# Sums of squares behind the first GLU pair, and the prompt's token rows requested ahead of the first key panel

## The chip, the cores and the metric

The kernel runs on the 8 cores of one Trainium2 chip, cores 0 to 3 on one die and 4 to 7 on the other. Each core runs the same program on its own data. The metric is the device time in microseconds (us) of the slowest core; lower is better.

## The reference

One inference step of a decoder layer with two parallel branches, in float32: 512 new prompt tokens, and 8 sequences with 4 sample tokens each, at a width of 1024. What matters here is the beginning of the layer:

```python
hn = rmsnorm(x, mix_g)
z = hn @ w_in
q, k, v, o, ig, fg, glu_v, glu_g, g_a, g_b = jnp.split(z, IN_SPLITS, axis=-1)
lf_t = jax.nn.log_sigmoid(fg + b_if[N_HEADS:])      # forget gates, one per head and token
u = glu_v * jax.nn.sigmoid(glu_g)
uc, conv_buf_new = causal_dwconv(u, conv_buf, conv_w, conv_b)
```

`rmsnorm` divides each token's row by the root of its mean square. Then follow a matrix-memory attention over `q`, `k`, `v` with cumulated gates (`lf`), a depthwise convolution over 31 positions of `u`, the merging of both branches, and a gated feed-forward part. The outputs are the new hidden states and the new states of memory and convolutions.

## The kernel before

Each core owns 64 of the 512 prompt tokens, one sample sequence (4 tokens), and one half of a head's values. For the gated branch and the feed-forward part it works on its own tokens and those that the convolutions look back to (`GT` = 100 columns). For the keys, one block of values and the gates it works on all tokens (`TK` = 516 columns).

**Weights** come as panels of 1,024 KB (128 partitions x 2,048 float32), in the order `PANELS`: 8 GLU panels, 5 key panels (`k`; its first 128 columns are the block of values; the last panel is half), 4 for `q`, and so on. They land in a ring of 8 places. SyncE issues all these loads from one queue, in order: `load(panel)` (L460) waits, from the ninth panel on, until the panel eight places earlier has been used. Key panel 0 is the ninth, so its load waits for the end of the first GLU pair. Other loads are interleaved at fixed places of the loop (L479 to L489): `xt` (all tokens, transposed, 2,064 KB) ahead of the last GLU panel, `pk1` (403 KB of small vectors and convolution weights) ahead of key panel 1, `xn` (the prompt's token rows, 2,048 KB) and `pk2` (611 KB) ahead of key panel 2.

**TensorE** works through a list written by hand, whose order is also the list `JOBS` (L117): job number n writes PSUM bank n modulo 8. At the start:

- `rso` (L593 to L595): sums of squares of the core's own tokens, 8 products of `ones` with `xsq`; from them ScalarE takes the root and VectorE the reciprocal `rso`. The first job.
- `("glu", i)`, i = 0 to 3 (L598): two panels each, 32 products with `xog`, the own tokens times the norm's weights. They wait for `xog_ready` and for their panels; the first panel comes in two halves. The root `rso` is applied behind them, on VectorE.
- `("kg", i)` (L604): gate inputs of all tokens, with `xhi` and `xlo`, the two parts of the float32 input made of `xt` by ScalarE and VectorE.
- `all_tokens(b)` (L577), blocks b = 0 to 8: the block's weights in two parts (`whi` by ScalarE, `wlo` by VectorE) with `xhi` and `xlo`; 48 products in two halves. Block 0 is the values.
- Between the blocks stand the small steps of the gates: `gates` (L619, behind block 1), `B` (L632, behind block 3; waits for `lf`), `aT` (L642, behind block 4), `Ms`, `own`, `Mb`.

A float32 product shows as two records in the trace.

**ScalarE** runs in program order: `xsq`, the root for `rso`, three GLU gates (L972), the 8 pieces of `xhi` (L982), the rounding `whi` of blocks 0 and 1 (L938, waits for key panel 0), the fourth GLU gate, copies of `kg`, then it waits for `xn` (L989) and takes the sums of squares of its four row blocks (L994), with the outputs of block 0 and the rounding of block 2 in the middle; then a root (L995), the outputs of block 1, the rounding of block 3, and so on.

**VectorE**, also in order: three GLU pairs, `xlo`, `wlo` 0 and 1 (L1229), the fourth GLU pair (L1238), the sample tokens' convolution, and then halves of the prompt's convolution (L1258 to L1261) that alternate with `wlo` 2 and 3; behind them `rsn` (L1271), the reciprocal of the root that came from `xn`, and with it the gates down to `lf` (L1286). **GpSimd** convolves 5 of the 8 channel blocks once the fourth GLU pair is done (L1599 to L1612); VectorE takes that up at L1370.

Of the kernel before, what the change touches and what calls it, by code (L numbers as in the profile page):

```python
# [40 lines left out]
GT = GP + ND  # L41
# [71 lines left out]
def _all(b):  # L113
    return [("k", b, 0), ("k", b, 1)]

JOBS = (["rso"] + [("glu", i) for i in range(4)] + [("kg", 0), ("kg", 1)]  # L117
        + _all(0) + _all(1) + ["gates"] + _all(2) + _all(3) + ["B"]
        + _all(4) + ["aT", "aTd"] + _all(5) + ["Ms"] + _all(6) + ["own"] + _all(7) + ["Mb"] + _all(8)
        + [("q", 0), ("q", 1), ("kd", 0), ("kd", 1)]  # L120
# [4 lines left out]
        + [("up", 0), ("xT", 1), "r2"] + [("up", i) for i in range(1, KF // 2)] + [("down", i) for i in range(len(PIECES))])  # L125
JOB_AT = {j: i for i, j in enumerate(JOBS)}

# [9 lines left out]
def build_program():  # L137
    nc = bass.Bass("TRN2", target_bir_lowering=False)

    def dram(name, shape, kind):  # L140
        return nc.dram_tensor(name, shape, F32, kind=kind).ap()
# [5 lines left out]
    xn_d = dram("xn", [P, NBLK, D], "ExternalInput")  # L147
# [21 lines left out]
    def sb(name, shape, offset=None, dt=F32):  # L169
        size = 4  # L170
        for n in shape[1:]:
            size *= n
        if offset is None:
            offset = at[0]
            at[0] += (size + 31) // 32 * 32
        assert offset + size <= nc.sbuf_usable_end, (name, offset + size, nc.sbuf_usable_end)
        return nc.alloc_sbuf_tensor_at(name, shape, dt, offset=offset)
# [63 lines left out]
    xn = sb("xn_sb", [P, NBLK, D], offset=reg_n[0])  # L241
# [39 lines left out]
    xog = sb("xog", [P, KB, GT])  # L281
# [23 lines left out]
    rso = sb("rso", [P, GT])  # L305
# [66 lines left out]
    with ExitStack() as ctx:  # L372
        bank = [ctx.enter_context(nc.psum_tensor(f"bank{i}", [P, 512], F32)) for i in range(BANKS)]

        def sem(name):
            return ctx.enter_context(nc.semaphore(name))
# [4 lines left out]
        xo_in, mg_in, xt_in, xn_in, pk1_in, pk2_in, cs_in = (sem(n) for n in ("xo_in", "mg_in", "xt_in", "xn_in", "pk1_in", "pk2_in", "cs_in"))  # L381
# [17 lines left out]
        S = {n: sem(n) for n in names}  # L399
# [31 lines left out]
        def panel_at(panel):  # L431
            return ring[:, PANEL_AT[panel] % RING, :]
# [5 lines left out]
        def used(eng, panel):  # L438

            if panel in FIRST_AT:  # L440
                eng.wait_ge(S["first_used"], FIRST_AT[panel] + 1)
            elif panel[0] == "down":
                eng.wait_ge(S["down_used"], panel[1] + 1)
            else:
                full(eng, last_job_of(panel))
# [12 lines left out]
        @block.sync  # L458
        def _(sp):
            def load(panel):  # L460
                kind, i = panel
                n = PANEL_AT[panel]
                if n >= RING:

                    used(sp, PANELS[n - RING])
                src, dst = (own_d if kind in own_d else shared_d)[kind][i], panel_at(panel)
                if panel == ("k", KEYB // 2):

                    src, dst = (x.rearrange("p (k c) -> p k c", k=KB)[:, :, 0:P] for x in (src, dst))
                if n == 0:  # L470

                    sp.dma_start(dst[:, 0:PANEL // 2], src[:, 0:PANEL // 2]).then_inc(first_in, 16)
                    src, dst = src[:, PANEL // 2:PANEL], dst[:, PANEL // 2:PANEL]
                sp.dma_start(dst, src).then_inc(panel_in[n % RING], 16)

            sp.dma_start(xo[:, :, :], xo_d).then_inc(xo_in, 16)
            sp.dma_start(mg[:, :], mg_d).then_inc(mg_in, 16)
            sp.dma_start(wg[:, :, :], wg_d).then_inc(wg_in, 16)
            for panel in PANELS:  # L479
                if panel == ("k", 1):  # L480
                    sp.dma_start(pk1[:, :], pk1_d).then_inc(pk1_in, 16)
                if panel == ("glu", 7):
                    sp.dma_start(xt[:, :, :], xt_d).then_inc(xt_in, 16)
                if panel == ("k", 2):
                    sp.dma_start(xn[:, :, :], xn_d).then_inc(xn_in, 16)
                    sp.dma_start(pk2[:, :], pk2_d).then_inc(pk2_in, 16)
                if panel == ("v", 0):
                    sp.dma_start(cs[:, :, :, :], cs_d).then_inc(cs_in, 16)
                load(panel)  # L489
            sp.wait_ge(S["y_ready"], 1)  # L490
            sp.dma_start(y_o[:, 0:HALF], y[:, 0:HALF]).then_inc(outs_done, 16)

            sp.wait_ge(outs_done, 16 * 7)
            sp.wait_ge(cs_out, 16)

        @block.tensor
        def _(pe):
            mm, turn_over = nc.tensor.matmul, nc.tensor.transpose

            def project(job, panels, rhs, n=WN):  # L500

                claim(pe, job)
                out = of(job)
                col = 0
                for panel in panels:
                    if panel != PANELS[0]:
                        panel_ready(pe, panel)
                    w = panel_at(panel).rearrange("p (k c) -> p k c", k=KB)
                    for c in range(2):
                        for k in range(KB):  # L510
                            if panel == PANELS[0] and c == 0 and k == 0:
                                pe.wait_ge(first_in, 16)
                            if panel == PANELS[0] and c == 0 and k == KB // 2:
                                panel_ready(pe, panel)
                            t = mm(out[:, col:col + n], w[:, k, c * P:c * P + P], rhs(panel, k),  # L515
                                   start=k == 0, stop=k == KB - 1)
                        col += n
                    through(t, panel)
                filled(t, job)

            def two_panels(kind, i, rhs, n=WN):
                project((kind, i), [(kind, 2 * i), (kind, 2 * i + 1)], rhs, n)
# [67 lines left out]
                    filled(t, ("k", b, i))  # L590

            pe.wait_ge(S["ones_set"], 1)  # L593
            pe.wait_ge(S["xsq_ready"], 1)
            sums("rso", [xsq[:, k, :] for k in range(KB)])  # L595

            pe.wait_ge(S["xog_ready"], 1)
            for i in range(4):  # L598
                two_panels("glu", i, lambda panel, k: xog[:, k, :], GT)

# [248 lines left out]
            for ks in (range(KB // 2 - 1), range(KB // 2 - 1, KB)):  # L850
                if 0 not in ks:
                    taken(pe, ("xT", 1))
                for col in range(4):
# [3 lines left out]
                    panel = ("up", col // 2)  # L857
# [912 lines left out]
```

## Time and profile before

| | us |
|---|---|
| timed runs | 376.08, 377.50, 377.78 |
| their median | 377.5 |
| profiled execution, slowest core (7) | span 376.8; no time of its own is recorded beside the span |
| spans of the other cores | 371.4 to 376.6 |
| TensorE busy, core 7 | 351.8 (93%) |
| VectorE, ScalarE, GpSimd busy, core 7 | 231.3, 157.0, 66.5 |

The profile is of one execution, and a core's rows count from that core's first instruction. TensorE is busy nearly all the time, so what it loses in waits, and what it loses while its clock is granted at half speed, is what there is to gain. The DMA engines are busy for 9 tenths or more of each slice from 9 to 75 us, and for 8 tenths or more from about 179 to 349 us. In the chain of waits that ends last, the landing of `xn` holds 9% of the span.

### The profile page before, as it was taken

The page shows a single profiled execution, that of the slowest core. Times are in us where ns is not written, and L with a number is a line of the kernel's source. Part 1 is how long each engine was busy: PE and PEld are TensorE (multiplying, and loading weights), DVE is VectorE, ACT ScalarE, POOL GpSimd, SP SyncE. Part 2 cuts the span into 40 slices and gives each one's busy share as a digit, 9 for nine tenths or more (in the row PEclk, how much of TensorE's full clock was granted, in tenths as well). Part 3 has the DMA queues.
Part 4 walks back from the last instruction along what each step waited for, and adds up shares of the span by engine and source line. Part 5 has one row for each costly group of instructions (what it writes and reads, how often), then busy time and mean ns, then how long its engine had stood idle before and what let it go on. Part 6 is the DMA issues. An engine that isn't in the chain of part 4 may idle for free.

```text
span 376.8 us, 7513 instructions; the slowest of 8 cores (371.4 to 376.8 us)
## 1 busy us (share of the span) xinstructions
PE 351.8 (93%) x2822; PEld 334.4 (89%) x2822; DVE 231.3 (61%) x422; ACT 157.0 (42%) x228; POOL 66.5 (18%) x70
## 2 busy tenths in 40 slices
PE   2899798889999999999989999989999999999992
PEld 2899798889999987889979999989999999997872
DVE  1212785854274068468689789962456646899953
ACT  2010709362225114377994687622210100444824
POOL 0000068888888100000000000000000000000000
PEclk9999999969999999999999999999999999999998
DMA  5999999960315830026889999998999999889501
GB/s 127 357 325 324 338 321 323 325 234 2 113 50 189 296 140 2 1 69 229 283 246 332 305 332 334 336 359 273 335 327 343 338 313 285 317 278 303 213 0 31
DMA packets 14383, 90.89 MB, mean 241 GB/s; under 512 B 1776, under 2 KB 3184, under 8 KB 4108
## 3 DMA queue, kind: packets, MB, share of 16 engines
q1 hardware_dynamic: 13508, 88.16, 70.2%
q10 hardware_dynamic: 840, 2.25, 2.0%
q8 instruction: 23, 0.38, 0.4%
q14 instruction: 12, 0.10, 0.1%
HBM read 88.60 MB, written 1.81 MB: 240 GB/s over the span
## 4 chain that ended last, share of the span: by engine, by line
PE 69%; DMA 11%; DVE 7%; issue 5%; ACT 5%; SPq 1%; DVEq 0%; ACTq 0%
PE bank L515 25%; DMA xn_sb<-xn 9%; PE bank L544 4%; PE bank L737 4%; PE bank L545 4%; PE bank L546 4%; DVE ring_rest L1354 4%; PE bank L587 3%; PE bank L896 3%; PE bank L895 3%; PE bank L894 3%; PE bank L588 3%; PE bank L589 3%; DMA ring<-w_glu 2%; PE bank L698 2%
## 5 line engine op out<-in xcount | busy, mean ns | idle before, releaser
L1354 DVE TENSOR_TENSOR ring_rest<-ring,hi 128x2048 fp32r<-128x2048 f32 x37 | 83.3, 2286 | 7.4 <-ACT hi L951 5.9
L515 PE MATMUL bank<-uc,ring 128*128 128x96 f32 x640 | 71.7, 275 | 0.0
L515 PEld LDWEIGHTS bank<-uc,ring 128*128 128x128 f32 x640 | 71.5, 192 | 0.0
L951 ACT ACTIVATE hi<-ring 128x2048 fp32r<-128x2048 f32 x26 | 48.9, 1915 | 5.6 <-DMA ring<-w_out 3.9
L587 PE MATMUL bank<-xhi,whi 128*128 128x258 f32 x144 | 42.2, 293 | 1.0 <-DVE wlo L1229 1.0
L589 PE MATMUL bank<-xhi,wlo 128*128 128x258 f32 x144 | 41.6, 289 | 0.0
L588 PE MATMUL bank<-xlo,whi 128*128 128x258 f32 x144 | 41.5, 288 | 0.0
L515 PE MATMUL bank<-xog,ring 128*128 128x100 f32 x256 | 31.3, 288 | 2.8 <-DMA ring<-w_glu 2.8
L515 PEld LDWEIGHTS bank<-xog,ring 128*128 128x128 f32 x256 | 31.0, 204 | 3.2 <-issue 3.2
L1611 POOL TENSOR_TENSOR uc<-uc,ctmp 128x330 f32<-128x330 f32 x30 | 32.9, 1097 | 4.3
L1610 POOL TENSOR_TENSOR ctmp<-upad,pk_sb 128x330 f32<-128x330 f32 x30 | 29.2, 972 | 4.6 <-POOL uc L1611 0.5
L587 PEld LDWEIGHTS bank<-xhi,whi 128*128 128x128 f32 x144 | 28.1, 195 | 1.3 <-issue 1.1
L544 PE MATMUL bank<-hi,hno_hi 128*70 128x256 f32 (+1 forms) x96 | 27.3, 285 | 1.5 <-DVE ring_rest L1354 1.4
L588 PEld LDWEIGHTS bank<-xlo,whi 128*128 128x128 f32 x144 | 28.1, 195 | 0.0
L589 PEld LDWEIGHTS bank<-xhi,wlo 128*128 128x128 f32 x144 | 28.0, 195 | 0.0
L545 PE MATMUL bank<-ring_rest,hno_hi 128*70 128x256 f32 (+1 forms) x96 | 26.8, 279 | 0.0
L546 PE MATMUL bank<-hi,hno_lo 128*70 128x256 f32 (+1 forms) x96 | 26.8, 279 | 0.0
L1229 DVE TENSOR_TENSOR wlo<-ring,whi 128x1024 fp32r<-128x1024 f32 x9 | 12.1, 1358 | 21.2 <-ACT whi L938 21.1
L1616 POOL COPY ub<-pk_sb 128x88 f32<-128x88 f32 x1 | 0.3, 263 | 135.3 <-PE bank L546 135.3
L958 ACT ACTIVATE hi<-ring 128x2048 fp32r<-128x2048 f32 x11 | 20.8, 1909 | 7.9 <-DMA ring<-w_down 5.1
L1155 ACT ACTIVATE sgf<-cva 128x140 f32<-128x140 f32 x11 | 3.5, 319 | 45.5 <-DVE cva L1555 45.4
L1555 DVE SCALAR_TENSOR_TENSOR cva<-ub,pk_sb,cva 128x70 f32<-128x70 f32 x88 | 19.7, 287 | 2.3
(297 smaller groups left out, 683.6 us busy)
## 6 DMA issues: line engine op xcount, KB each, us to landing
ring<-w_up SPq DMA_DIRECT2D x22, 1024.0 KB, 9.1
ring<-w_down SPq DMA_DIRECT2D x11, 1024.0 KB, 6.6
ring<-w_glu SPq DMA_DIRECT2D x7, 1024.0 KB, 18.0
ring<-w_k SPq DMA_DIRECT2D x4, 1024.0 KB, 29.8
ring<-w_q SPq DMA_DIRECT2D x4, 1024.0 KB, 16.3
ring<-w_v SPq DMA_DIRECT2D x4, 1024.0 KB, 5.3
ring<-w_o SPq DMA_DIRECT2D x4, 1024.0 KB, 5.9
ring<-w_ga SPq DMA_DIRECT2D x4, 1024.0 KB, 5.5
```

What stands on the lines that cost most here:

```text
L515: t = mm(out[:, col:col + n], w[:, k, c * P:c * P + P], rhs(panel, k), start=k == 0, stop=k == KB - 1)
L544: mm(out, hi[:, k, :], whi_m[:, k, :], start=k == 0 and col == 0, stop=False)
L545: mm(out, hi[:, k, :], wlo_m[:, k, :], start=False, stop=False)
L546: t = mm(out, lo[:, k, :], whi_m[:, k, :], start=False, stop=k == KB - 1 and col > 0 and last)
L587: mm(out, whi[:, b % 2, k, :], xhi[:, k, half], start=k == 0, stop=False)
L588: mm(out, whi[:, b % 2, k, :], xlo[:, k, half], start=False, stop=False)
L589: t = mm(out, wlo[:, b % 2, k, :], xhi[:, k, half], start=False, stop=k == KB - 1)
L951: fn(place(m)[0][:, :], panel_at(SPLIT[m]), ACT.Copy).then_inc(S["mixw_hi_ready"], 1)
L958: fn(down_places[i % DOWN_HI][:, :], panel_at(("down", i)), ACT.Copy).then_inc(S["downw_hi_ready"], 1)
L1354: return tt(dst, x, hi.bitcast(F32), ALU.subtract)
L1610: link(tt(ctmp[:, :, :], upad[:, 0:n, j:j + WP], tap(j), ALU.mult))
L1611: link(tt(uc[:, 0:n, 0:WP], uc[:, 0:n, 0:WP], ctmp[:, :, :], ALU.add))
```

## The change

It moves two things. In TensorE's list (and in `JOBS`, which follows it) the sums `rso` go from the first place to the second, behind the first GLU pair. In SyncE's loop the request for `xn` goes from its place ahead of key panel 2 to one ahead of key panel 0. `pk2` stays ahead of key panel 2.

```diff
-JOBS = (["rso"] + [("glu", i) for i in range(4)] + [("kg", 0), ("kg", 1)]
+JOBS = ([("glu", 0), "rso"] + [("glu", i) for i in range(1, 4)] + [("kg", 0), ("kg", 1)]
...
                 if panel == ("glu", 7):
                     sp.dma_start(xt[:, :, :], xt_d).then_inc(xt_in, 16)
+                if panel == ("k", 0):
+                    sp.dma_start(xn[:, :, :], xn_d).then_inc(xn_in, 16)
                 if panel == ("k", 2):
-                    sp.dma_start(xn[:, :, :], xn_d).then_inc(xn_in, 16)
                     sp.dma_start(pk2[:, :], pk2_d).then_inc(pk2_in, 16)
...
+            pe.wait_ge(S["xog_ready"], 1)
+            two_panels("glu", 0, lambda panel, k: xog[:, k, :], GT)
             pe.wait_ge(S["ones_set"], 1)
             pe.wait_ge(S["xsq_ready"], 1)
             sums("rso", [xsq[:, k, :] for k in range(KB)])

-            pe.wait_ge(S["xog_ready"], 1)
-            for i in range(4):
+            for i in range(1, 4):
                 two_panels("glu", i, lambda panel, k: xog[:, k, :], GT)
```

## Rows read from the trace of the kernel before

**Rows 1.** The cores: span and mean granted TensorE clock.
```profile
core 4: 375.5 us, clock 0.990
core 7: 376.8 us, clock 0.988
```

**Rows 2.** L645 on cores 7, 4, 6; then L637 on cores 4, 6: ns, first to last.
```profile
L645 PE MATMUL bank<-pk_sb,a x8: 272/272/273, 88.3 to 89.0; 128*4 128x128 f32 x8
...
L645 PE MATMUL bank<-pk_sb,a x8: 272/272/273, 85.6 to 86.4; 128*4 128x128 f32 x8
...
L645 PE MATMUL bank<-pk_sb,a x8: 272/272/273, 82.9 to 83.7; 128*4 128x128 f32 x8
...
L637 PE MATMUL bank<-lf,pk_sb x8: 244/252/253, 75.7 to 77.8; 128*128 128x4 f32 x8
...
L637 PE MATMUL bank<-lf,pk_sb x8: 168/253/253, 74.6 to 76.7; 128*128 128x4 f32 x8
```

**Rows 3.** Timeline of TensorE, core 7: start, us, line, [idle before <-releaser].
```profile
6.93 3.71 PE L529 MATMUL bank<-xsq,ones 128*128 128x100 f32 x16 [6.93 <-ACT xsq L966]
11.59 27.48 PE L515 MATMUL bank<-xog,ring 128*128 128x100 f32 x224 [0.94 <-DMA ring<-w_glu]
40.97 3.79 PE L515 MATMUL bank<-xog,ring 128*128 128x100 f32 x32 [1.90 <-DMA ring<-w_glu]
...
48.35 0.28 PE L587 MATMUL bank<-xhi,whi 128*128 128x258 f32 x1
...
62.27 0.36 PE L587 MATMUL bank<-xhi,whi 128*128 128x258 f32 x1 [1.04 <-DVE wlo L1229]
...
76.91 0.35 PE L637 MATMUL bank<-lf,pk_sb 128*128 128x4 f32 x2 [2.85 <-DVE lf L1286]
```

**Rows 4.** Windows of TensorE, core 7: us, busy (begun), clock, DMA share, GB/s.
```profile
15.00:16.00 1.00, 1.00 (x7) 1.00 1.06 377
17.00:18.00 1.00, 1.00 (x11) 1.00 1.00 328
78.00:84.50 6.50, 6.50 (x32) 0.50 0.59 223
```

**Rows 5.** Timeline of ScalarE, core 7.
```profile
44.22 2.01 ACT L938 ACTIVATE whi<-ring 128x1024 fp32r<-128x1024 f32 x2 [1.13 <-DMA ring<-w_k]
...
56.55 1.06 ACT L994 ACTIVATE EW<-xn_sb 128x1024 f32<-128x1024 f32 x1 [7.35 <-DMA xn_sb<-xn]
```

**Rows 6.** Timeline of VectorE, core 7.
```profile
45.38 2.55 DVE L1229 TENSOR_TENSOR wlo<-ring,whi 128x1024 fp32r<-128x1024 f32 x2 [1.08 <-ACT whi L938]
...
60.79 1.23 DVE L1229 TENSOR_TENSOR wlo<-ring,whi 128x1024 fp32r<-128x1024 f32 x1 [3.82 <-ACT whi L938]
...
71.04 0.18 DVE L1271 RECIPROCAL rsn<-ssqn 128x4 f32<-128x4 f32 x1 [0.17 <-DVE uc L1261]
```

**Rows 7.** Timeline of SyncE's DMA issues, core 7.
```profile
9.95 0.78 SPq L474 DMA_DIRECT2D ring<-w_glu  x1
21.29 0.33 SPq L474 DMA_DIRECT2D ring<-w_k  x1
...
22.98 0.78 SPq L485 DMA_DIRECT2D xn_sb<-xn  x1
```

**Rows 8.** Lines L938 and L994 on core 4: ns, first and last start.
```profile
L938 ACT ACTIVATE whi<-ring x9: 1044/1052/1062, 44.9 to 100.2; 128x1024 fp32r<-128x1024 f32 x9
...
L994 ACT ACTIVATE EW<-xn_sb x4: 1057/1060/1062, 55.6 to 60.9; 128x1024 f32<-128x1024 f32 x4
```

**Rows 9.** Timelines of GpSimd and VectorE, core 7: the convolution handed over.
```profile
123.41 0.74 POOL L1612 TENSOR_TENSOR uc<-uc,pk_sb 128x330 f32<-128x330 f32 x1
...
133.70 1.15 DVE L1370 TENSOR_REDUCE ucsum<-uc 128x70 f32<-128x560 f32 x1
```

**Rows 10.** Timelines of TensorE on cores 4 and 3: the last GLU panel.
```profile
41.87 3.79 PE L515 MATMUL bank<-xog,ring 128*128 128x100 f32 x32 [2.66 <-DMA ring<-w_glu]
...
41.24 5.42 PE L515 MATMUL bank<-xog,ring 128*128 128x100 f32 x32 [1.68 <-DMA ring<-w_glu]
```

## The prediction

> **What bounds the kernel now.** I read the cores view first. The time is that of the slowest core, and the cores do not agree: core 7 takes 376.8 us, core 4 takes 375.5 [rows 1]. So I looked for the place where they part. As a milestone I took the transposition of `a` (L645), the first matmul behind block 4 of the key product: 88.3 us on core 7, 85.6 on core 4, 82.9 on core 6 [rows 2]. From there core 7 needs 376.8 - 88.3 = 288.5 us and core 4 needs 375.5 - 85.6 = 289.9. The rest is nearly the same everywhere; the cores differ by what happens before 90 us, which is also where the change is.
>
> In that stretch the TensorE timeline of core 7 shows four waits [rows 3]: 0.94 us before the first GLU panel, 1.90 before the last GLU panel, 1.04 before block 2 (L587) and 2.85 before `B` (L637), which waits for `lf`. A fifth loss is no wait: the clock. From 78 to 84.5 us the granted clock is 0.50, the 1.2 GHz level, and only 32 matmuls begin [rows 4]; that is the price of the wait for `lf`. `B` up to L645 takes 88.3 - 76.9 = 11.4 us on core 7, 9.9 on core 4 (75.7 to 85.6) and 8.3 on core 6 (74.6 to 82.9), where TensorE met no wait [rows 2, 3].
>
> Why `lf` is late: the ScalarE timeline shows it idle for 7.35 us until `xn` lands at 56.5 us [rows 5]. Its queue is in order, so the outputs of blocks 0 and 1 and the rounding of blocks 2 and 3 stand behind that wait; on VectorE `wlo` 2 waits 3.82 us for its rounding, the convolution and `wlo` 3 stand behind it, and `rsn` comes at 71.04 [rows 6]. The same ScalarE timeline shows something else: ScalarE had waited for the first key panel too, which landed at 44.22, and TensorE needed it at 48.35 [rows 3, 5].
>
> **Part one, the sums behind the first GLU pair.** What this removes is nothing on the path: the first pair cannot begin earlier than 11.59, since it waits for its panel and not for the sums, which ended at 6.93 + 3.71 = 10.64 [rows 3]. What it adds is the same 16 matmul records behind the pair. Thirty-two records of that size took 3.79 at full speed [rows 3], so 16 take 1.9. The first pair was slow up to about 16 us (7 records begin in the us from 15, against 11 in the us from 17, though the column of the granted clock reads 1.00 for both) [rows 4], and the sums were slow too, so how much of that slow spell they used up is unknown: nothing if it ends at 16 again; at most 16 - 6.93 = 9.1 us of slow running from 11.59, which is 4.7 more than the 4.4 of before and costs half, 2.3. So the end of the GLU pairs moves by 1.9 to 4.2 us. The cover: the wait of 1.90 for the last panel, and then the wait for the first key panel below. I take 0. Without the cover it would be 0 to 2.3. The root, `hno` and the first gate on VectorE move by the same few us; they are covered by the second GLU pair, behind which the next gate stands, and no TensorE work asks for `hno` before `gates` (L625). The DMA issue of the first key panel waits for the first pair, not for the sums, and stands in a queue that is busy until after 44 us.
>
> **Part two, the request for `xn`.** SyncE issued the last GLU panel at 9.95, the first key panel (after the first GLU pair) at 21.29, then the pack, the second key panel and `xn` at 22.98 [rows 7]. Now `xn` follows the last GLU panel at once, at about 10.7, past three DMAs: key panel 0 (1,024 KB), the first pack (403 KB) and key panel 1 (1,024 KB). The DMA engines are busy throughout (a share of 1.00 in the us from 17) [rows 4], so nothing is won in transfer time: `xn` is early and these three are late by the time that 2,048 KB take. From the landing of key panel 0 to that of `xn` 3,475 KB arrived: 12.33 us on core 7 [rows 5], 55.6 - 44.9 = 10.7 on core 4 [rows 8]. The share of `xn` is 2,048/3,475: 7.3 us on core 7, 6.3 on core 4.
>
> What is late next: ScalarE's `whi` 0 waits for key panel 0, in front of its look at `xn`, so the early `xn` is of no use to it until then. From the start of `whi` 0 to TensorE takes 45.38 - 44.22 = 1.16 us, half the `wlo` pair, 1.28 [rows 5, 6], and some 0.2 for the signal: 2.6. Block 0 starts at 44.22 + 7.3 + 2.6 = 54.1 on core 7 (before: 48.35) and at 44.9 + 6.3 + 2.6 = 53.8 on core 4. TensorE stands still from the end of the gate product for 3.5 to 5.7 us, more than the 2.85 that cost the clock at `B`. So I expect block 0 at 1.2 GHz. The bounds are 0 (the clock holds) and the 3.1 that core 7 lost at `B` (11.4 - 8.3); core 4 lost 1.6. I take 2.2, half of the 4.4 slow us after the first panel, the nearest case of dense matmuls after a long rest.
>
> From there, on either core: blocks 0 and 1 with `gates`, 62.27 - 48.35 - 1.04 = 12.9; clock 2.2; blocks 2 and 3, 74.06 - 62.27 = 11.8 (74.06 being 76.91 less its wait); `B` to L645 without a wait, 8.3 [rows 2, 3]. Sum 35.2. Is `lf` there in time? On core 7 VectorE is 7.3 later behind `wlo` 1, but the 3.82 that it lost to `whi` 2 was made by the wait for `xn` and should go, so `rsn` comes at 71.04 + 7.3 - 3.8 = 74.5, and `B` follows it by 76.91 - 71.04 = 5.9 [rows 3, 6]: 80.4. If all of the 3.82 stays, that is 84.2. TensorE comes at 54.1 + 12.9 + 2.2 + 11.8 = 81.0. I take the first, since after the change ScalarE has `xn` in hand when it gets there: the wait for `lf` is just gone; the other bound would add 3.2.
>
> So L645 comes at 54.1 + 35.2 = 89.3 on core 7 (before 88.3) and at 53.8 + 35.2 = 89.0 on core 4 (before 85.6). With 288.5 and 289.9 behind: 377.8 and 378.9. Core 7 trades its stalls almost evenly; core 4, which had paid less, pays in full and becomes the slowest. GpSimd's convolution starts behind the fourth gate, hence up to 7.3 later: it would end at 124.2 + 7.3 = 131.5, and VectorE takes its result at 133.7 [rows 9], so that stays covered, with 2.2 to spare. The profiled execution was 376.8 and the median of the runs is 377.5; the slowest core gains 378.9 - 376.8 = 2.1, so **379.6 us**.
>
> **Rivals.** *The clock holds in block 0.* The rows show waits that cost it and waits that do not: 2.66 us before the last GLU panel on core 4 left 32 records at 3.79, 1.68 on core 3 made them 5.42 [rows 10]. Against it, a rest of 3.5 to 5.7 us is longer than any that went unpunished. Core 4 then reaches `B` 2.2 earlier, at 78.5, and waits for `lf`, which comes 0.3 before the 80.4 of core 7, like its panel (51.2 against 51.5): 1.6 of the 2.2 is lost again, 379.6 - 2.2 + 1.6 = 379.0.
>
> *The clock falls a second time, at `B`*, where the matmuls have 4 columns, on a core that is already last: 1.6 to 3.1 more, 381.2 to 382.7. With eight cores, and only the slowest counted, this needs one unlucky core. The Trainium skill ("TensorE: Matmul & The Clock Gate", Terms) prices a throttled spell at its length times the share of clock lost; on core 7 at `B`, with the clock low for 6.5 us at least [rows 4], that is an estimated 3.3 where the rows give 3.1, and this rival would end at 382.9.
>
> *The other side: key panel 0 is not late.* If transfers already queued do not hold up a later one, block 0 starts where it did, the `xn` wait goes, and `lf` is in time with no fall of the clock: core 7 is spared 1.04 + 2.85 + 3.1 = 7.0, and all cores come to L645 near the 82.9 that core 6 has now [rows 2]. Core 4 would end at 82.9 + 289.9 = 372.8, 4.0 under the slowest of before: 373.5. It decides if panel 0 is delayed by less than the slack that it had, 48.35 - 44.22 - 2.6 = 1.5 us. Against it, panel 0 was issued at 21.29 and landed at 44.22, after all that was ahead of it, and `xn` took from 22.98 to 56.5 [rows 5, 7]. The Trainium skill ("DMA: Bandwidth & Descriptors", Queues, rings and completion order) says that each DMA engine takes its ring in order but that a later transfer may finish its writes first; that rule leaves this rival open, and the landings above speak against it.
>
> **How the numbers follow.** Forecast (378.5 to 380.5) 0.47; clock holds 0.18; clock falls twice 0.25; panel 0 not late 0.10. The range leaves out the last and the top of the third: 376.8 to 382.3. Half a per cent, about what a measurement of this kernel can tell from no change, is 1.9 us: 375.6 and 379.4. Faster: the last rival, 0.10. Slower: all of the second fall and a little over half of the forecast, 0.52. The same: the rest, 0.38.
>
> **What would show it.** Right: TensorE's first GLU matmul still near 11.6; ScalarE idle some 7 us before `whi` 0 with the key panel as the releaser, none before the squares of `xn`; block 0 starting at 53 to 54.5; granted clock 0.50 in it on most cores; little or no wait at L637; L645 near 89 on all cores, closer together than now. Wrong: block 0 before 51, or the squares ahead of `whi` 0 in time, or L645 under 87 on the slowest core.

## The result, and the profile of the changed kernel

The changed kernel takes 400.07 us (median of 7 runs, 399.77 to 408.79); the kernel before took 377.03 beside it (7 runs, 376.06 to 377.78). The ratio is 1.0617, with a 95% interval of 1.0589 to 1.0645. The forecast was 379.6 with a range of 376.8 to 382.3: the time lies 18 us outside it. The profiled execution took 400.06.

The cores view, as for the kernel before (us and mean granted clock):

```profile
core 1: 398.5 us, clock 0.902
core 2: 377.4 us, clock 0.988
core 3: 378.9 us, clock 0.983
...
core 7: 397.4 us, clock 0.901
```

Next the TensorE timelines of core 7, then 3 (start, us, line, idle before and releaser). Line numbers are one or two higher than before.

```profile
10.52 9.70 PE L516 MATMUL bank<-xog,ring 128*128 128x100 f32 x64 [10.52 <-DMA ring<-w_glu]
...
52.16 0.55 PE L588 MATMUL bank<-xhi,whi 128*128 128x258 f32 x1 [4.94 <-DVE wlo L1231]
...
80.42 0.31 PE L639 MATMUL bank<-lf,pk_sb 128*128 128x4 f32 x2
...
53.46 0.36 PE L588 MATMUL bank<-xhi,whi 128*128 128x258 f32 x1 [0.94 <-DVE wlo L1231]
```

The rows answer to [rows 3]: the first pair starts near where it did, block 0 (L588) comes 3.8 us later on core 7 and behind a rest of 4.94 us, and the wait for `lf` is gone there (L639). On core 3, the last line, the rest is only 0.94. The ScalarE timeline of core 7 shows why, against [rows 5]:

```profile
49.63 2.00 ACT L940 ACTIVATE whi<-ring 128x1024 fp32r<-128x1024 f32 x2 [7.44 <-DMA ring<-w_k]
...
54.51 1.04 ACT L996 ACTIVATE EW<-xn_sb 128x1024 f32<-128x1024 f32 x1
```

ScalarE waits for the first key panel, and no longer for `xn`. The milestone of [rows 2], the transposition of `a`, first on core 3, then on core 7 (ns, first to last start):

```profile
L647 PE MATMUL bank<-pk_sb,a x8: 272/272/273, 89.5 to 90.3; 128*4 128x128 f32 x8
...
L647 PE MATMUL bank<-pk_sb,a x8: 295/306/306, 91.1 to 92.0; 128*4 128x128 f32 x8
```

From there core 3 needs 378.9 - 89.5 = 289.4 us, as cores 7 and 4 did before (288.5 and 289.9); core 7 needs 397.4 - 91.1 = 306.3, which is 17.8 more than its 288.5 of before. So nearly all of the loss lies behind the stretch that I had worked out. The windows of TensorE (us, busy and matmuls begun, granted clock, DMA share, GB/s), core 7, then core 2:

```profile
50.00:54.00 4.00, 1.84 (x8) 0.50 1.01 361
54.00:58.00 4.00, 4.00 (x26) 0.70 0.99 336
58.00:61.00 3.00, 3.00 (x28) 1.00 0.97 307
62.00:83.00 21.00, 21.00 (x160) 0.81 0.74 247
84.00:87.00 3.00, 3.00 (x16) 0.50 0.52 213
146.00:155.00 9.00, 9.00 (x49) 0.50 0.00 0
150.00:200.00 50.00, 49.94 (x272) 0.78 0.18 64
156.00:223.00 67.00, 66.92 (x400) 0.81 0.44 148
224.00:230.00 6.00, 6.00 (x53) 1.00 0.97 273
...
132.00:141.00 9.00, 9.00 (x88) 1.00 0.48 154
150.00:200.00 50.00, 48.02 (x346) 1.00 0.54 174
```

The fall that was forecast is there: 0.50, the 1.2 GHz level, in block 0; by 58 us the clock is back at 1.00, the 2.4 GHz level. Then, on six cores, it falls again, to 0.81, which is neither of the two levels, and stays there from about 62 to about 224 us, with no wait ahead of that fall. It ends in the middle of the same work. On core 7 two stretches inside the spell are at 0.50: one at 84 to 87 us, behind the products with 4 columns of `B`, and one at 145 to 155 us, mostly in products with 66 and 4 columns, while TensorE stays busy; core 2, without the spell, runs these at 1.00, at 132 to 141 us. Outside the two, slices of half a us and of one us read 0.81 throughout, so 0.81 is no mean of 0.50 and 1.00. A window that holds such a stretch reads less than 0.81: the 0.78 from 150 to 200 us here and in the runs below is a mean of 0.81 and 0.50. What 0.81 does to one kind of work is seen in the groups from 63 to 76 us, core 2, then core 7 (number of records, then busy and mean ns):

```profile
L589 PE MATMUL bank<-xlo,whi 128*128 128x258 f32 x33 | 9.3, 283 | 0.0
...
L589 PE MATMUL bank<-xlo,whi 128*128 128x258 f32 x29 | 8.8, 304 | 0.0
```

In the same 13 us the key product gets 29 records through for 33, while TensorE stays busy: a slower clock shows as busy time, not as a wait.

### The profile page after: what moved, and what is told of

It is laid out like the page before. It is cut to its first block, busy times and chain, and to the rows that moved or that the text cites. A ratio compares the mean times of both kernels' runs of the same rounds, so it can differ in the third digit from the quotient of the medians.

```text
span 398.5 us, 7513 instructions; the slowest of 8 cores (377.4 to 398.5 us)
## 1 busy us (share of the span) xinstructions
PE 374.4 (94%) x2822; PEld 355.3 (89%) x2822; DVE 232.9 (58%) x422; ACT 157.6 (40%) x228; POOL 67.1 (17%) x70
## 4 chain that ended last, share of the span: by engine, by line
PE 81%; DMA 9%; issue 4%; DVE 3%; ACT 1%; SPq 0%; DVEq 0%; ACTq 0%
PE bank L516 25%; DMA ring<-w_k 7%; PE bank L588 5%; PE bank L545 5%; PE bank L546 5%; PE bank L547 5%; PE bank L589 5%; PE bank L590 5%; PE bank L739 5%; PE bank L700 3%; PE bank L898 3%; PE bank L897 3%; PE bank L896 3%; DMA ring<-w_glu 2%; DVE ring_rest L1356 2%
## 5 line engine op out<-in xcount | busy, mean ns | idle before, releaser
L588 PE MATMUL bank<-xhi,whi 128*128 128x258 f32 x144 | 46.0, 319 | 4.0 <-DVE wlo L1231 4.0
L589 PE MATMUL bank<-xlo,whi 128*128 128x258 f32 x144 | 45.1, 313 | 0.0
L590 PE MATMUL bank<-xhi,wlo 128*128 128x258 f32 x144 | 45.1, 313 | 0.0
L516 PE MATMUL bank<-xog,ring 128*128 128x100 f32 x256 | 31.9, 292 | 11.3 <-DMA ring<-w_glu 11.3
L516 PEld LDWEIGHTS bank<-xog,ring 128*128 128x128 f32 x256 | 31.7, 208 | 11.3 <-issue 11.3
L588 PEld LDWEIGHTS bank<-xhi,whi 128*128 128x128 f32 x144 | 32.7, 227 | 4.4 <-issue 4.2
L589 PEld LDWEIGHTS bank<-xlo,whi 128*128 128x128 f32 x144 | 32.7, 227 | 0.1
L590 PEld LDWEIGHTS bank<-xhi,wlo 128*128 128x128 f32 x144 | 32.7, 227 | 0.0
L545 PE MATMUL bank<-hi,hno_hi 128*70 128x256 f32 (+1 forms) x96 | 28.5, 297 | 0.0
L546 PE MATMUL bank<-ring_rest,hno_hi 128*70 128x256 f32 (+1 forms) x96 | 27.9, 291 | 0.0
L547 PE MATMUL bank<-hi,hno_lo 128*70 128x256 f32 (+1 forms) x96 | 27.9, 290 | 0.0
L1231 DVE TENSOR_TENSOR wlo<-ring,whi 128x1024 fp32r<-128x1024 f32 x9 | 12.9, 1443 | 25.1 <-ACT whi L940 25.0
```

What stands on the lines that cost most here:

```text
L545: mm(out, hi[:, k, :], whi_m[:, k, :], start=k == 0 and col == 0, stop=False)
L546: mm(out, hi[:, k, :], wlo_m[:, k, :], start=False, stop=False)
L547: t = mm(out, lo[:, k, :], whi_m[:, k, :], start=False, stop=k == KB - 1 and col > 0 and last)
L588: mm(out, whi[:, b % 2, k, :], xhi[:, k, half], start=k == 0, stop=False)
L589: mm(out, whi[:, b % 2, k, :], xlo[:, k, half], start=False, stop=False)
L590: t = mm(out, wlo[:, b % 2, k, :], xhi[:, k, half], start=False, stop=k == KB - 1)
```

## The experiments

**Theories.** *The rest*: TensorE's rest ahead of block 0, on both cores of a pair, and the dense key blocks directly behind it, set off the spell; nothing else of the change matters. *The load*: the spell comes from what now runs beside the key blocks, the late transfers and ScalarE's squares of `xn`, and would come without a rest. Later a third had to be told apart: *the chip*, since the later runs were made on other chips (e1 to e5 and e7 to e9 on one, e6 and e10 to e12 on a second, e13 to e16 on a third).

**e1_sums_only**: the sums behind the first pair, `xn` where it was. (Diff against the changed kernel; the others against the kernel before, where nothing else is said.)

```diff
-                if panel == ("k", 0):
-                    sp.dma_start(xn[:, :, :], xn_d).then_inc(xn_in, 16)
                 if panel == ("k", 2):
+                    sp.dma_start(xn[:, :, :], xn_d).then_inc(xn_in, 16)
```

> Only the first part of the change: the sums behind the first GLU pair; xn is requested where it was, ahead of key panel 2. Two theories on the changed kernel, in which six of eight cores run at a granted clock of 0.78 to 0.81 from about 62 to 223 us. Rest theory: the spell comes from TensorE standing still for 4 to 5 us on most cores at once, ahead of block 0, and all starting again into dense matmuls. Load theory: it comes from what the engines and DMAs do together after 50 us (squares of xn on ScalarE, convolution, transfers) now that they are shifted. Both expect no spell here and 376 to 378 us, since nothing behind the GLU pairs is moved: the sums cost 1.9 us that lie in the wait for the last GLU panel. If the moved sums are themselves the cause: spell, about 400 us.

377.36 us (10 runs) against 376.52, ratio 1.0017 (0.9987 to 1.0046). Two of the ten executions had pairs in the spell; of the kernel before 1 of 13 beside it, and 9 of 68 in all. Part one alone costs nothing that can be measured, as forecast.

**e2_xn_only**: the early `xn`, the sums where they were.

```diff
+                if panel == ("k", 0):
+                    sp.dma_start(xn[:, :, :], xn_d).then_inc(xn_in, 16)
                 if panel == ("k", 2):
-                    sp.dma_start(xn[:, :, :], xn_d).then_inc(xn_in, 16)
```

> Only the second part: xn requested ahead of key panel 0, the sums first as before. Rest theory and load theory both expect the spell of 0.78 to 0.81 and 397 to 401 us on the slowest core, with TensorE waiting 4 to 6 us ahead of block 0. If the spell needs both parts, 378 to 380 us, as the prediction had it.

399.17 us (398.61 to 400.28, 5 runs), ratio 1.0595 (1.0563 to 1.0626); 15 of 20 pairs in the spell. So it is part two. In the profile two pairs are in it and two are not. The TensorE timelines and windows of cores 0, 1, 2 and 3:

```profile
52.22 0.55 PE L588 MATMUL bank<-xhi,whi 128*128 128x258 f32 x1 [2.74 <-DVE wlo L1230]
63.00:100.00 37.00, 37.00 (x298) 0.95 0.52 175
...
51.81 0.36 PE L588 MATMUL bank<-xhi,whi 128*128 128x258 f32 x1 [0.38 <-DVE wlo L1230]
...
51.50 0.36 PE L588 MATMUL bank<-xhi,whi 128*128 128x258 f32 x1 [2.56 <-DVE wlo L1230]
63.00:100.00 37.00, 36.91 (x266) 0.78 0.50 175
...
52.10 0.36 PE L588 MATMUL bank<-xhi,whi 128*128 128x258 f32 x1 [2.50 <-DVE wlo L1230]
```

Core 0 rested longer than core 2 and fell to 0.50 in block 0, but its partner, core 1, had hardly rested: no spell. Cores 2 and 3 both rested, core 2 without any fall to 0.50, and both are in the spell. So neither the rest of one core nor its fall in block 0 decides.

**e4_filler**: the whole change, with 40 products of block 0's size in the rest; their results are overwritten by block 0. (Against the changed kernel.)

```diff
+            spare = of(("k", 0, 0))[:, 0:TK // 2]
+            for k in range(40):
+                mm(spare, xhi[:, k % KB, 0:P], xhi[:, k % KB, 0:TK // 2], start=True, stop=True)
             for b in range(2):
                 all_tokens(b)
```

> The changed kernel, and 40 matmuls of the size of block 0's (about 4.9 us) ahead of block 0 into a bank that block 0 then starts anew, so that TensorE works where it stood still; transfers, ScalarE, VectorE and GpSimd stay as in the changed kernel. Rest theory: no spell on any core, block 0 at full clock at 52 to 54 us, 375 to 378 us. Load theory: the spell is still there, 395 to 400 us. That the clock just falls in block 0 and rises in all cores at once (the rise as the cause) is also gone here, so this run does not tell rest and rise apart.

381.03 us (380.6 to 381.26, 4 runs), ratio 1.0118 (1.0088 to 1.0148), and 0 of 16 pairs in the spell. The rest theory had expected that too, with 375 to 378 us, which was too low. Timeline and windows of TensorE, core 7:

```profile
50.78 4.98 PE L619 MATMUL bank<-xhi 128*128 128x258 f32 x40
55.60 0.28 PE L588 MATMUL bank<-xhi,whi 128*128 128x258 f32 x1
...
58.00:61.00 3.00, 3.00 (x27) 1.00 0.97 317
150.00:200.00 50.00, 48.03 (x340) 1.00 0.51 169
```

The transfers are as late as in the changed kernel; only the rest is gone, and with it 19 us, though on core 7 the filler makes block 0 later, at 55.60. That this is within 1.5 us of the 379.6 of the forecast is no proof of its sum: block 0 runs at full clock here.

**e5_rest_only**: the kernel before, all transfers as they were, with a wait ahead of block 0 for work of VectorE that is not needed there.

```diff
+            pe.wait_ge(dve_chain, 4)
             for b in range(2):
                 all_tokens(b)
```

> The kernel before, with its transfers and its order, and one wait more: TensorE stands ahead of block 0 until VectorE has ended the sample tokens' convolution, at 53.2 us in the profile of before, so about 5 us of rest on every core; xn still lands at 56.5. Rest theory: the spell comes here too, 397 to 402 us, with nothing of the change in it. Load theory: no spell; the rest costs its 5 us and some 2 us of clock, less what the wait for lf gives back, 379 to 382 us.

400.69 us (400.23 to 401.73, 4 runs), ratio 1.0642 (1.0591 to 1.0693), 13 of 16 pairs. Core 7, timeline and window:

```profile
52.65 0.36 PE L587 MATMUL bank<-xhi,whi 128*128 128x258 f32 x1 [2.08 <-DVE uc L1252]
...
150.00:200.00 50.00, 49.95 (x272) 0.78 0.20 66
```

A rest of 2.08 to 4.79 us by core, with nothing else changed, makes the whole loss. The load theory falls.

**e8_few_columns**: the whole change, the rest filled with 22 products of 4 columns, 44 records (overwritten too; against the changed kernel).

```diff
+            spare = of(("k", 0, 0))
+            for k in range(22):
+                mm(spare[:, 0:4], ones[:, :], xog[:, k % KB, 0:4], start=True, stop=True)
```

> The changed kernel with 22 matmuls of 4 columns (about 4.9 us at full clock, float32) ahead of block 0: TensorE is not idle there but moves hardly any columns, as in B. If the spell is set off by the step from little to much work in the array, it is there again, 396 to 400 us. If by TensorE standing still and starting anew, it is not: 378 to 382 us, with the clock fallen in block 0.

402.53 us (402.38 to 402.87, 4 runs), 13 of 16 pairs. Core 7:

```profile
47.46 4.97 PE L619 MATMUL bank<-xog,ones 128*128 128x4 f32 x44
52.29 0.36 PE L588 MATMUL bank<-xhi,whi 128*128 128x258 f32 x1
...
150.00:200.00 50.00, 49.94 (x274) 0.78 0.19 66
```

TensorE is never idle here and the spell comes all the same. "Rest" therefore includes work with few columns; a filler must be of the size of the work behind it, as in e4, to be known to help.

**e7_short_rest** and **e12_rest_mid**: e5 with an earlier release.

```diff
+            pe.wait_ge(S["u_ready"], 4)     # e7
+            pe.wait_ge(dve_chain, 2)        # e12
```

> The kernel before with a shorter rest: TensorE stands ahead of block 0 until the fourth GLU pair is done on VectorE, 49.7 us in the profile of before, 0 to 1.5 us of rest. In the runs so far the spell came on just those pairs of cores (0 and 1, 2 and 3, ...) of which both rested 2.0 us or more ahead of block 0, and on no pair of which one rested 1.1 us or less. By that no spell here, 376 to 379 us. If any common wait sets it off, about 398.

> The kernel before with a rest of middle length: TensorE stands ahead of block 0 until VectorE has ended the first step of the sample tokens' convolution, 51.3 us in the profile of before: 1 to 3.3 us of rest, by core. In the profiles so far a pair of cores fell into the spell when the shorter of its two rests was 2.0 us or more (9 pairs) and did not when it was 1.1 us or less (11 pairs). By that some pairs with and some without, split by the shorter rest; the time with any pair in it 396 to 400 us. If the split is chance, pairs with a shorter rest of over 2 us without the spell, or the reverse.

e7 was inconclusive: 375.62, 377.77, 395.59 and 406.66, the last two with one and two pairs in the spell. The profile is of the second of these, with rests of 0 to 1.15 us; no profile shows how long the cores rested in the last two. e12 took 376.78 (10 runs, 375.47 to 421.75), ratio 1.0011 (0.9991 to 1.0031), one execution with pairs in the spell. In its profile cores 0 and 1 rested so:

```profile
50.76 0.36 PE L587 MATMUL bank<-xhi,whi 128*128 128x258 f32 x1 [1.06 <-DVE prod_d L1250]
...
51.02 0.36 PE L587 MATMUL bank<-xhi,whi 128*128 128x258 f32 x1 [3.02 <-DVE prod_d L1250]
```

Cores 6 and 7 rested 0.18 and 3.19. In each pair one core had hardly rested, and no pair was in the spell, as with cores 0 and 1 of e2. Over the profiles of the changed kernel, e2, e5 and e12, every pair in the spell had both cores resting 2.0 us or more ahead of block 0 (9 pairs), and in every pair without it one core had rested 1.1 or less (7 pairs). No pair's shorter rest lay between the two, though e12 was meant to split the pairs there.

**e9_rest_block4** and **e10_rest_q**: the same rest elsewhere, ahead of block 4, and ahead of the q projections (float32, 96 columns).

```diff
+            pe.wait_ge(pool_chain, 27)
             all_tokens(4)
...
+            pe.wait_ge(pool_chain, 57)
             for i in range(2):
                 two_panels("q", i, work)
```

> The kernel before with a rest in another place: TensorE stands ahead of block 4, behind B, until GpSimd has ended the 27th step of its convolution, about 83 us, 3 to 6 us of rest on each core, with the DMA engines almost idle by then. Rest theory: the spell starts about 9 us behind the restart, near 92 us, and the time is 393 to 402 us. If the rest counts only together with the transfers and the other engines' work around 55 us: no spell, 379 to 384 us.

> The kernel before with a rest in a third place: TensorE stands ahead of the q projections, behind block 8, until GpSimd has ended the 57th step of its convolution, about 119 us, 3 to 8 us of rest by core, at a time when no prompt transfers and little on ScalarE and VectorE run. The matmuls behind the rest are float32 with 96 columns, which begin half as densely as block 0's. If a rest of both cores of a pair is enough wherever it stands: the spell from about 125 us and 398 to 405 us. If it needs the dense matmuls of the key blocks behind it: none, 381 to 387 us.

e9: 402.74 us (400.36 to 403.71, 6 runs); each execution had a pair in the spell, but only 9 of 24 pairs. Timelines and windows of cores 0 and 4:

```profile
84.28 0.55 PE L587 MATMUL bank<-xhi,whi 128*128 128x258 f32 x1 [7.25 <-POOL uc L1612]
120.00:200.00 80.00, 79.95 (x500) 0.79 0.38 113
...
83.42 0.55 PE L587 MATMUL bank<-xhi,whi 128*128 128x258 f32 x1 [6.10 <-POOL uc L1612]
120.00:200.00 80.00, 77.57 (x583) 1.00 0.49 160
```

All cores rested 3.9 to 7.3 us, and only cores 0 and 1 had the spell. So the length of the rest alone doesn't decide; what lies around it does too, and e9 doesn't tell what. On core 0 the spell ran from 91 to 253 us (the 0.79 holds a stretch at 0.50 too): again some 160 us, at another place in the program.

e10: 385.28 us (384.34 to 385.75, 4 runs), ratio 1.0234 (1.021 to 1.0258), no pair in the spell. Core 0:

```profile
117.53 12.73 PE L515 MATMUL bank<-hno,ring 128*128 128x96 f32 x82 [5.99 <-POOL uc L1612]
...
114.00:125.00 11.00, 7.46 (x37) 0.53 0.17 71
150.00:224.00 74.00, 71.84 (x530) 1.00 0.63 195
```

A rest of 5.6 to 7.6 us by core ahead of this work costs itself and a stretch at the 1.2 GHz level, and no spell. The expectation calls these products half as dense as block 0's. At full clock they begin no less often (48 in 5 us on core 0 here, 27 in 3 us in the 258-column products of core 2 of the changed kernel); what differs is the 96 columns of each.

**e3_xn_behind_k0**, **e6_both_behind_k0**, **e11_glu_filler**: `xn` behind key panel 0 and the pack instead of ahead of them, so that the panel keeps its time; in e6 with the sums moved too; in e11, as e3 with 8 products (overwritten) ahead of the last GLU panel, to fill the wait of [rows 10].

```diff
                     sp.dma_start(pk1[:, :], pk1_d).then_inc(pk1_in, 16)
+                    sp.dma_start(xn[:, :, :], xn_d).then_inc(xn_in, 16)
...
                 if panel == ("k", 2):
-                    sp.dma_start(xn[:, :, :], xn_d).then_inc(xn_in, 16)
```

and in e11:

```diff
+                    if panel == ("glu", 7):
+                        last = panel_at(("glu", 6)).rearrange("p (k c) -> p k c", k=KB)
+                        for k in range(KB):
+                            mm(of(("k", 0, 0))[:, 0:n], last[:, k, 0:P], rhs(panel, k), start=True, stop=True)
                     if panel != PANELS[0]:
```

> The kernel before with xn requested ahead of key panel 1, behind key panel 0 and the first pack, and nothing else of the change. Key panel 0 lands at 44.2 as before, xn near 52 instead of 56.5, key panel 1 near 55 instead of 49; no rest ahead of block 0, none or under 1 us ahead of B, so the clock seldom falls at B. L645 at 81 to 84 us on all cores, and 370 to 374 us. Were a rest needed for nothing and any shift of transfers enough for the spell of 0.78 to 0.81: about 398.

> The kernel before with the sums behind the first GLU pair, as in the change, and xn requested behind key panel 0 and the first pack instead of ahead of key panel 0. The sums fill 1.9 us of TensorE's wait for the last GLU panel. Rest theory: no rest ahead of block 0, so the spell of 0.78 to 0.81 comes seldom, and 371 to 375 us where it does not. If the wait for the last GLU panel is what sets off the spells that also come now and then without a rest ahead of block 0, they should be rarer here than with xn behind key panel 0 alone (7 of 12 executions there).

> The kernel before with xn requested behind key panel 0 and the first pack, and 8 additional matmuls (16 records, 1.9 us, into a bank that block 0 starts anew) ahead of the last GLU panel, where TensorE waits 1.1 to 4.2 us. Same two readings as with the moved sums: 371 to 375 us without the spell; if the wait for the last GLU panel sets off the remaining spells, clearly fewer than 7 of 12 executions have one; if that wait has no part in them, about half.

e3: 394.11 us in the median of 12, because 7 executions had one pair in the spell; the others took 373.17 to 376.2, ratio 0.9957 (0.9921 to 0.9994). Beside it, on the same chip, the kernel before had a pair in it in 5 of 17. e6: 374.08 us (372.98 to 376.39, 10 runs), ratio 0.9939 (0.9916 to 0.9962), no pair in the spell. e11: 374.51 us (372.89 to 376.51, 12 runs), ratio 0.9952 (0.9929 to 0.9975), none either. But e6 and e11 ran on another chip than e3, where the kernel before had pairs in it in 1 of 27 executions: that the filler, or the sums, take the spells out of e3 is not shown. Without the spell e3 was expected at 370 to 374, which most of its undisturbed runs miss. e6 gains because `xn` comes 6 us earlier than in [rows 5] and block 0 is not late. Its slowest core, 5: the only wait of TensorE up to 90 us, and ScalarE's wait for `xn`.

```profile
11.12 10.00 PE L515 MATMUL bank<-xog,ring 128*128 128x100 f32 x64 [11.12 <-DMA ring<-w_glu]
...
50.61 1.06 ACT L995 ACTIVATE EW<-xn_sb 128x1024 f32<-128x1024 f32 x1 [2.03 <-DMA xn_sb<-xn]
```

**e13 to e16** ran on a third chip, all four side by side, to tell the rest from the chip. e13 is e6 with the wait of e5, e14 is e6, e15 is e10, and e16 is e5 with 24 float32 products of 100 columns (overwritten) between the rest and block 0:

```diff
             pe.wait_ge(dve_chain, 4)
+            spare = of(("k", 0, 0))
+            for k in range(24):
+                mm(spare[:, 0:GT], ones[:, :], xog[:, k % KB, :], start=True, stop=True)
```

> Both moves with xn behind key panel 0 (374.1 without a wait), and TensorE made to wait ahead of block 0 for the first convolution product on VectorE. On the same chip as the three runs beside it. If a rest ahead of the dense key blocks sets off the spell on any chip and in any order of the transfers, most pairs show a granted clock near 0.90 over the span and the time is 374 + 2 to 4 for the wait + some 20 = 395 to 400. If the spells belonged to the chip of the earlier runs, or to xn ahead of key panel 0, it is 375 to 379 and every pair keeps 0.98 or more.

> Both moves with xn behind key panel 0, without the wait: the same program that took 374.1, now beside a kernel that rests on the same chip. If the missing rest is what keeps it out of the spell, 373 to 376.5 again with no pair in the spell, while the kernel that rests is in it. If its ten undisturbed executions were those of a chip without spells, then the kernel that rests is undisturbed here too, or this one shows spells like it.

> The kernel before with a rest of some 6 us ahead of the q projections (float32 with 96 columns) in place of block 0; it took 385.3 without a spell, on a chip on which no long rest ahead of block 0 had been run. If what follows the rest decides, it is 384 to 386 again with no pair in the spell on a chip where the rest ahead of block 0 sets it off. If the chip decided, spells come here: 400 to 406.

> The kernel before with the rest ahead of block 0, and between the rest and block 0 another 24 float32 products of 100 columns whose results are overwritten. They take 5.7 us at full clock, 2 to 3 more if the clock is low behind the rest, and end with it granted in full. If the spell needs the dense key blocks directly behind the rest, while the clock is still low or has just risen, it does not come: 377 + 2 to 4 (rest) + 6 to 9 = 385 to 390. If a rest somewhere ahead of the dense work is enough, it comes: 405 to 411.

e13: 400.46 us (400.08 to 401.6, 4 runs), ratio 1.0627 (1.0589 to 1.0665), 16 of 16 pairs in the spell; in its profile every core rested 2.87 us or more. e14, the same program without the wait: 373.45 us (372.52 to 375.21, 6 runs), ratio 0.991 (0.9878 to 0.9942), 0 of 24. Core 2 of e13:

```profile
53.25 0.55 PE L587 MATMUL bank<-xhi,whi 128*128 128x258 f32 x1 [5.67 <-DVE uc L1253]
...
150.00:200.00 50.00, 49.94 (x272) 0.78 0.19 68
```

One line of code between them is worth 27 us, the wait itself among them. e15: 385.13 us (384.63 to 386.01, 4 runs), ratio 1.0218 (1.0176 to 1.026), no pair in the spell, on the chip where e13 had all of them. So the chip is not the cause, and what follows the rest matters. e16: 386.14 us in the median of 5; 3 executions of 385.36 to 386.14 without the spell and two, 404.87 and 407.67, with one and two pairs in it: 3 of 20 pairs. Ratio of those without it 1.023 (1.0189 to 1.0271). Cores 2 and 4:

```profile
52.57 8.56 PE L618 MATMUL bank<-xog,ones 128*128 128x100 f32 x48 [4.00 <-DVE uc L1255]
150.00:200.00 50.00, 48.03 (x331) 1.00 0.42 129
...
52.55 7.20 PE L618 MATMUL bank<-xog,ones 128*128 128x100 f32 x48 [4.01 <-DVE uc L1255]
150.00:200.00 50.00, 49.94 (x266) 0.75 0.13 45
```

The 0.75 of core 4 is a mean of 0.81 and 0.50 again. The rest was 4.0 us on both cores, and 1.85 to 4.37 over all eight. With slower work between it and the key blocks the spell came in far fewer pairs (3 of 20, against 13 of 16 in e5 and 16 of 16 in e13), but not in none; the expectation had either all or none.

## Why the prediction was wrong

- *Part one costs nothing.* Right: the first pair waits for its panel, as forecast, and e1 came at a ratio of 1.0017. The panel lets it start at 10.2 to 11.3 on the eight cores, a little before the 11.59 that I had as its earliest.
- *Key panel 0 is late, `xn` early in vain.* Right in kind, too large in size: `whi` started at 49.63 on core 7, 5.4 us later than before [rows 5], where I had 7.3. The rival in which the panel is not late is out. Block 0 started at 52.16 there, where I had 54.1.
- *TensorE rests 3.5 to 5.7 us.* On core 7 4.94, on the five others in the spell 3.30 to 4.48. On cores 2 and 3 only 1.39 and 0.94: their last GLU panel had already run at the 1.2 GHz level after its own wait. The forecast had one rest for all cores.
- *The wait for `lf` is just gone.* Right on six cores; cores 2 and 3 kept 1.7 and 1.5.
- *Block 0 to L645 takes 35.2, and 288.5 to 289.9 follow.* On core 3, without the spell: 89.5 - 53.46 = 36.0 and 289.4. Its 378.9 is the figure that was forecast for the slowest core, but that is luck: its clock held in block 0, so the 2.2 of the sum is not in it, and 1.5 of wait for `lf` and a fall of the clock at `B` (0.83 from 78 to 88 us) are.
- *"The bounds are 0 (the clock holds) and the 3.1 that core 7 lost at `B`. I take 2.2."* **This is the step that failed.** The fall to 0.50 in block 0 came, as forecast, on the six cores that rested 3.3 us or more. But the bound above was taken from the only fall that the profile before priced, the one at `B`, and so every rival that I priced stayed within a few us. The real price of the rest is that fall and a spell of 160 us. In the terms of the sum, on core 7: block 0 started 1.9 us earlier than forecast (52.16 for 54.1), block 0 to L647 took 91.1 - 52.16 = 38.9 for 35.2, which is 3.7 more, and what follows took 306.3 for 288.5, which is 17.8 more. That is the whole 19.6 us by which its 397.4 lies above the 377.8 forecast for it. e4 and e5 show it from both sides, e13 and e14 once more.

The profile before held no row of this state, and the largest fall that it showed was no bound on another kind. I had also priced the clock core by core, where this one came by pairs.

The Trainium skill ("TensorE: Matmul & The Clock Gate", Part 1) tells of a third state, 13/16 of the clock for a whole die, once three of its cores run dense matmuls, for as long as the load lasts. The 0.81 that the trace grants in the spell, outside its stretches at 0.50, agrees with that figure (13/16 is 0.8125). The rest differs in the profiles: pairs of cores (cores 2 and 3 at 1.00 beside 0 and 1), an end at 224 us with the same work going on, and eight cores that ran the same key blocks at 1.00 in the kernel before and in e14.

The die may have a part in it all the same. Of the kernels without such a rest, 7 executions had two pairs in the spell (3 of the kernel before, 2 of e1, one each of e7 and e12), and each time they were the two pairs of one die. Six of these took 416 to 422 us, with at least one pair at a mean clock of 0.81 to 0.83 over its whole span, where one spell of 160 us makes 0.90: a longer spell, of which there is no profile.

**What stays open.** Why pairs, and what the die has to do with it; why some 160 us, and at times longer; why the clock falls to 0.50 inside it with TensorE busy; why a rest ahead of block 4 sets it off less often; what sets it off now and then in the kernel before, in e3 and in e7, which in their profiles (of executions without it) rest 1.15 us at most ahead of block 0. Whether it is the step in the work itself or the rise of the clock behind it isn't separated: core 2 of e2 had the spell without a fall, but its partner's clock did fall (0.84 from 50 to 61 us).

## What to carry to other kernels

A rest of TensorE that neighbouring cores share, directly ahead of dense matmuls, can cost far more than itself: here 2 to 5 us of waiting cost some 20. Request a large transfer early only behind whatever the dense stage waits for: the same two moves with `xn` behind key panel 0 and the pack beat the kernel before by 0.6 to 0.9%. If the rest can't be avoided, fill it with products of the size of those that follow, as e4 did, and read the granted clock over the whole span afterwards, since a lower clock shows as busy time and not as a wait.

## What the runs showed of the hardware

- A granted clock of 0.81, beside 1.00 and 0.50, for 159 to 165 us wherever it began, on all 38 cores that are in the spell in a profile: 61.9 to 223.5 on core 7 of the changed kernel, 91 to 253 on core 0 of e9.
- In these profiles it is shared by cores 0 and 1, 2 and 3, 4 and 5, 6 and 7, not by a die: the two cores of each of the 19 pairs have it for the same length, to within 0.1 us, and other pairs of the same die are at 1.00.
- Inside it the clock can fall to 0.50 where it does not without it: on core 7 of the changed kernel from 145 to 155 us, mostly in products with 66 and 4 columns that follow each other without a wait; core 2, without the spell, ran them at 1.00.
- What TensorE did before it: a rest, or products of 4 columns (e8), on both cores of the pair, then the key blocks. Ahead of float32 products of 96 columns, a rest of 5.6 to 7.6 us gave only the 1.2 GHz level for a stretch (e10; no pair in the spell in e15, the same program).
- At 0.81 the key product ran at 29/33 = 0.88 of its rate, less of a loss than the clock's.
